# Two stages of a decoder trunk: the sixteen products with the upper weight parts of a tile ahead of its eight with the lower parts

### Which function is being tuned?

```python
xn = rmsnorm(x, norm1_g)
z = xn @ w_in + b_in                      # split into the inputs of four token mixers
...
gates = jax.nn.sigmoid(xn @ w_gate + b_gate).reshape(B, L, N_BRANCH, D_MODEL)
for i, o_br in enumerate((o_a, o_b, o_c, o_d)):
    merged = merged + gates[:, :, i] * (o_br @ w_branch[i])
x = x + merged @ w_out
g, up = jnp.split(rmsnorm(x, norm2_g) @ w_gate_up, 2, axis=-1)
x = x + (jax.nn.silu(g) * up) @ w_down
```

### Which lines change?

In z (apart from the first two tiles of the first layer, and from tile 7, which hands the slots of `x_hi` back) and in gate, TensorE waits for the block's `w_hi` at the start of a tile, takes the sixteen products with it, then waits for `w_lo` and takes the eight with that. The number of products, their operands and the signals to the other engines stay.

```diff
                 for t in range(0 if l else 2, NZ):
-                    wait_lo(pe, g0 + t)
                     bank_wait(pe, l, TZ + t)
+                    if t == C_TILES - 1:
+                        wait_lo(pe, g0 + t)
+                        for u in range(KC):
+                            mm = z_part(t, u)
+                            if u < KC - 1:
+                                mm.then_inc(xh_free, 1)
+                        mm.then_inc(blocks_done, 1)
+                        place[0] = t
+                        next(mix, None)
+                        continue
+                    pe.wait_ge(hi_done, g0 + t + 1)
                     for u in range(KC):
                         if t == 0:
                             pe.wait_ge(xl_done, x_part_at(l - 1, NX + u))
                         if t == C_TILES:
                             pe.wait_ge(xl_done, x_part_at(l, XN + u))
-                        mm = z_part(t, u)
-                        if t == C_TILES - 1 and u < KC - 1:
-                            mm.then_inc(xh_free, 1)
+                        hi_mm(ps[:, t % 2, 0:T], (g0 + t) % RING, u, x_hi[:, u, :], x_lo[:, u, :], u == 0)
+                    wait_lo(pe, g0 + t)
+                    for u in range(KC):
+                        mm = lo_mm(ps[:, t % 2, 0:T], (g0 + t) % RING, u, x_hi[:, u, :], u == KC - 1)
                     mm.then_inc(blocks_done, 1)
                     place[0] = t
                     next(mix, None)
 
                 for t in range(4 * KC):
-                    wait_lo(pe, g0 + G0 + t)
+                    pe.wait_ge(hi_done, g0 + G0 + t + 1)
                     bank_wait(pe, l, TG + t)
                     for u in range(KC):
-                        mm = split_mm(ps[:, t % 2, 0:T], (g0 + G0 + t) % RING, u, x_hi[:, u, :], x_lo[:, u, :], u == 0, u == KC - 1)
+                        hi_mm(ps[:, t % 2, 0:T], (g0 + G0 + t) % RING, u, x_hi[:, u, :], x_lo[:, u, :], u == 0)
+                    wait_lo(pe, g0 + G0 + t)
+                    for u in range(KC):
+                        mm = lo_mm(ps[:, t % 2, 0:T], (g0 + G0 + t) % RING, u, x_hi[:, u, :], u == KC - 1)
                     mm.then_inc(blocks_done, 1)
                     place[0] = G0 + t
                     next(mix, None)
```

### What does the profiler show before the change?

One profiled execution on the slowest core, in us unless ns is written; L12 is line 12 of the kernel. 1 busy time (PEld: TensorE's weight loads), 2 busy tenths in 40 slices (PEclk: granted clock), 3 DMA queues, 4 the chain that ended last, 5 costly groups with the idle time before them and its releaser, 6 DMA issues.

```text
span 1091.1 us, 20446 instructions
## 1 busy us (share of the span) xinstructions
PE 1081.3 (99%) x8539; PEld 1058.2 (97%) x8539; DVE 701.6 (64%) x1000; ACT 595.3 (55%) x894; POOL 454.0 (42%) x251
## 2 busy tenths in 40 slices
PE   9999999999999999999999999999999999999999
PEld 8999988999999999999999998999999999999998
DVE  7698789554875555555548956795367865555543
ACT  6665665677455444444446557657774464444431
POOL 2777655664642111101176876466737321111000
PEclk9999999999999999999999999999999999999999
DMA  8745443355555766555545454344545655555552
GB/s 268 277 157 182 141 152 121 117 156 154 160 173 193 210 204 187 169 167 167 181 152 158 142 179 152 126 136 136 155 138 171 193 176 185 159 159 167 180 168 86
DMA packets 62492, 181.51 MB, mean 166 GB/s; under 512 B 16416, under 2 KB 19232, under 8 KB 61728
## 3 DMA queue, kind: packets, MB, share of 16 engines
q1 hardware_dynamic: 61392, 176.07, 51.9%
q10 hardware_dynamic: 1008, 4.13, 1.1%
HBM read 174.94 MB, written 7.27 MB: 167 GB/s over the span
## 4 chain that ended last, share of the span: by engine, by line
PE 96%; ACT 2%; issue 1%; DMA 1%; DVE 1%; POOL 0%; SPq 0%; ACTq 0%; POOLq 0%
PE ps L437 30%; PE ps L442 30%; PE ps L438 29%; DMA x<-in_x 1%; PE ps L457 0%; PE ps L481 0%; PE ps L515 0%; PE ps L742 0%; PE ps L620 0%; PE ps L565 0%; ACT zg L1100 0%; PE ps L452 0%; PE ps L641 0%; ACT work L919 0%; DVE zg L1371 0%
## 5 line engine op out<-in xcount | busy, mean ns | idle before, releaser
L437 PE MATMUL ps<-x_hi,w_hi 128*128 128x288 f32 x1952 | 584.0, 299 | 4.6 <-ACT zg L911 2.9
L438 PE MATMUL ps<-x_lo,w_hi 128*128 128x288 f32 x1952 | 575.7, 295 | 0.0
L442 PE MATMUL ps<-x_hi,w_lo 128*128 128x288 f32 x1952 | 574.0, 294 | 0.0
L900 ACT ACTIVATE w_hi<-raw 128x1024 fp32r<-128x1024 f32 x314 | 326.0, 1052 | 144.7 <-PE ps L442 129.3
L1738 POOL TENSOR_TENSOR w_lo<-raw,w_hi 128x1024 fp32r<-128x1024 f32 x129 | 333.5, 2601 | 167.8 <-ACT w_hi L900 167.5
L437 PEld LDWEIGHTS ps<-x_hi,w_hi 128*128 128x128 f32 x1952 | 365.8, 187 | 11.7 <-issue 8.9
L442 PEld LDWEIGHTS ps<-x_hi,w_lo 128*128 128x128 f32 x1952 | 367.5, 188 | 0.0
L438 PEld LDWEIGHTS ps<-x_lo,w_hi 128*128 128x128 f32 x1952 | 366.6, 188 | 0.7
L1266 DVE TENSOR_TENSOR w_lo<-raw,w_hi 128x1024 fp32r<-128x1024 f32 x185 | 230.4, 1247 | 119.0 <-ACT w_hi L900 118.9
L1762 POOL TENSOR_TENSOR work<-work,rs 128x288 f32<-128x288 f32 x44 | 35.9, 815 | 238.0 <-ACT work L1227 238.0
L442 PE MATMUL ps<-h_hi,w_lo 128*128 128x288 f32 x352 | 104.4, 296 | 0.0
(11 more groups left out here) (244 smaller groups left out, 1059.7 us busy)
## 6 DMA issues: line engine op xcount, KB each, us to landing
raw<-in_w_up SPq DMA_DIRECT2D x88, 512.0 KB, 4.3
raw<-in_w_z SPq DMA_DIRECT2D x66, 512.0 KB, 3.6
raw<-in_w_gate SPq DMA_DIRECT2D x64, 512.0 KB, 3.5
raw<-in_w_branch SPq DMA_DIRECT2D x32, 512.0 KB, 3.5
raw<-in_w_down SPq DMA_DIRECT2D x32, 512.0 KB, 3.7
raw<-in_w_out SPq DMA_DIRECT2D x16, 512.0 KB, 3.5
raw<-in_w_down SPq DMA_DIRECT2D x16, 384.0 KB, 3.2
kv<-in_state ACTq DMA_DIRECT2D x2, 1024.0 KB, 5.0
```

The source lines that it names most:

```text
L437: pe.matmul(out, wh, rh, start=start, stop=False)
L438: pe.matmul(out, wh, rl, start=False, stop=False)
L442: return pe.matmul(out, w_lo[:, slot, u * UNIT:(u + 1) * UNIT], rh, start=False, stop=stop)
L900: act.activation(w_hi[:, slot, :], raw[:, slot, :], ACT.Copy).then_inc(hi_done, 1)
```

### How long did it take before?

| | before |
|---|---|
| time, median of 3 runs | 1092.81 us (1092.56 to 1092.82) |
| the profiled execution: its time, its span | 1092.95 us, 1091.1 us |
| granted TensorE clock | 1.00 |
| busy: PE, PEld | 1081.3 us (99%), 1058.2 us (97%) |
| busy: DVE, ACT, POOL | 701.6 us (64%), 595.3 us (55%), 454.0 us (42%) |
| chain that ended last: share of PE | 96% |
| L437, L438, L442 with `x_hi`, `x_lo`: count, mean of one | 1952 each; 299, 295, 294 ns |
| L900, `w_hi` of a block on ACT: count, mean | 314, 1052 ns |
| L1738, `w_lo` of a block on POOL: count, mean | 129, 2601 ns |
| L1266, `w_lo` of a block on DVE: count, mean | 185, 1247 ns |

### What did the forecast say?

The prediction took TensorE to bound z and gate; only the wait at tile 3 would go, and added waits would cost nothing: 1092.8 - 0.5 = 1092.3 us, range 1091.4 to 1093.4.

### Did it help?

The kernel needs nearly the same time, 0.18% more.

The changed kernel takes 1094.55 us (median of 20 runs), the kernel before 1093.03 us beside it (20 runs). By the medians the change makes the kernel slower by 1.52 us. The ratio estimated from all these runs is 1.0018, with a 95% interval of 1.0012 to 1.0024; that of the medians is 1.0014.

A forecast was written before the change was run, and what follows sets the result against it.

The forecast's parts named there:

- TensorE bounds z and gate, one product follows another every 0.13 us.: In z and gate: TensorE is busy nearly all the time at full clock; the change neither removes nor shortens a product.
- In tile 8 the product behind the wait takes 0.17 us to the next start instead of 0.13; 0.035 us is what a wait may cost.: Slower case, from tile 8 of z: 128 added waits cost 4.5 us, giving 1096.8 us; slower by over 0.2% had chance 0.09.
- The one wait for lower weights goes, 0.5 us.: Tile 3, first layer: 0.54 us lost waiting for lower weights; upper products first remove it, most kept, about -0.5 us.
- The output projection takes lower products in a row with a wait among them, so neither the order nor the wait costs anything.: Output projection of the kernel before: five starts in 0.66 us, 0.13 us each, so about 128 added waits cost nothing.

### Why was the prediction wrong?

**The main cause.** In tile 8 of z, counted from 0, TensorE is not the engine that sets the pace. This tile is the first on a freshly scaled input, whose chunks ScalarE and VectorE write one by one while tiles 7 and 8 run, and VectorE delivers one each 0.43 us. The last is there about 6.0 us after the start of tile 7, in whichever order TensorE takes its products. The old order had three products to do for each chunk as it came, 0.40 us of work that filled the 0.43 us, and three products behind the last. The new order has two for each chunk, waits for the rest of the 0.43 us, and keeps all eight products with the lower weights for the end: ten products instead of three stand behind the last chunk. That is seven more, 7 x 0.133 = 0.93 us, in each of two layers; measured from the last chunk to the next work are 0.65 us in the old order and 1.58 us in the new. The runs show it from both sides: with tile 8 alone put back to the old order the kernel took 1092.97 us, the time of before (1092.96 us); with tile 8 alone in the new order it took 1094.79 us. Putting one wait for the whole input in place of eight made the kernel slower, 1100.09 us, so that the waits themselves are not the cost, and 128 more waits for an input long written left the changed kernel's time at 1094.54 us.

**"TensorE bounds z and gate, one product follows another every 0.13 us."** This is the step that failed. It holds for tiles whose input lies ready, but was read from the share of busy time and from a stretch of such tiles around 100 us, and said of a stage with a tile of another kind. In its place the runs showed tile 8 held by VectorE at 0.43 us per chunk, and so a loss of 0.89 and 0.94 us in the two layers that the forecast put at nothing. The list of waits did not contradict it: it counts idle time between products, a product lasts 0.29 us in the trace, starts are 0.13 us apart, and so a wait of up to about 0.16 us (0.29 less 0.13) lies hidden under the product ahead. The Trainium skill, in "Perfetto Trace Analysis", section "Identifying the Most-Contended Engine", calls the busy share of products no good measure of how near TensorE is to its limit, since they are pipelined, and names the busy share of weight loads as one to use instead. The trace agrees: in tile 8 of the changed kernel products are busy for 4.38 of 4.38 us and weight loads for 3.37.

**"In tile 8 the product behind the wait takes 0.17 us to the next start instead of 0.13; 0.035 us is what a wait may cost."** The row was the right one and its reading was wrong. The 0.03 us are no price of a wait; they are what is left of VectorE's 0.43 us per chunk after three products of 0.133 us. With 128 more waits for an input long written, the starts behind them stayed 0.13 us apart. Read so, the row says what a new order with two products per chunk must do there. The forecast named tile 8 as a gauge for other tiles, and did not ask what the change does to tile 8.

**"The one wait for lower weights goes, 0.5 us."** Right in kind and nearly in size: tile 3 starts 0.52 us earlier relative to the tile ahead of it in the changed kernel's trace, 0.46 us with tile 8 put back. Most of it was not kept. With tile 8 put back some 0.27 us were lost again in small steps, whose cause is open, and at a mean clock of 1.000 the medians differ by 0.14 us (1092.78 against 1092.92 us).

**"The output projection takes lower products in a row with a wait among them, so neither the order nor the wait costs anything."** Nearly right for the tiles whose input lies ready: all 126 changed tiles but tile 8 together lost no more than the 0.27 us in the new order. It says nothing of a tile whose input still arrives.

**The sum.** +1.8 us for two tiles (0.885 + 0.936), -0.5 us at tile 3, +0.3 us in small steps: +1.6 us, and measured are 1.57 us at a mean clock of 1.000. The forecast was -0.5 us, 1092.3 us in all. It gave most of its chances to a change within 0.2%, and the ratio of 1.0018 is one; but that is a loss made where the forecast saw none, and that it stayed so small is luck, since only one tile of each layer is held up by its input in this way.

### What carries over to other kernels?

A reordering that costs nothing while all operands lie ready moves the end of a tile whose operands still arrive: count how many products stand behind the last arrival in either order. To find such tiles look at the code for waits inside a tile, and in the trace at the distances of starts, which show a pace (0.43 us for three products of 0.133 us) where the list of waits shows nothing. Where only one tile of a stage is of that kind, it can keep its own order; here that took away the loss, but won nothing against the kernel before (1092.97 against 1092.96 us).

### What did the runs show of the hardware that was not expected?

With one wait for the whole input of tile 8 in place of eight, an idle time of TensorE of 2.80 us was followed by a stretch at a granted clock of 0.50, that is 1.2 GHz, in both layers of the profiled execution; from the start of tile 8 to the next work 4.73 us passed in the first layer instead of the 3.2 us of 24 products at full clock. Two of the four executions of that kernel had a mean clock of 1.000, so the clock does not seem to fall each time; their idle times are in no trace.

The changed kernel's profiled execution shows such a stretch far from tile 8 (windows; columns as in those of tiles 7 and 8):

```profile
163.00:167.00 4.00, 2.53 (x64) 1.84 (x63) 3.90 (x11) 1.57 (x4) 0.00 (x0) 1.00 0.19 77
167.00:170.50 3.50, 3.50 (x16) 3.50 (x16) 3.45 (x12) 1.98 (x3) 2.78 (x2) 0.51 0.00 0
```

TensorE was busy for 2.53 of the 4.00 us before it. In the profiled execution of the kernel before it was busy for the same 2.53 of those 4.00 us, and the clock stayed at 1.00. The stretch set the work behind it back by 1.5 us, as much as the change did; the difference of the two profiled spans, 3.1 us, is thus no measure of the change. What decides which executions have one stays open: a mean clock below 1.000 was seen in 8 of 27 executions of the kernel before and in 7 of 20 of the changed one, but in none of 11 with the new order in tile 8 alone and none of 10 with the 128 added waits.

At half clock the starts were 0.24 us apart and at full clock 0.133 us, less than a factor of two. The Trainium skill, "TensorE: Matmul & The Clock Gate", section "Wait — 56ns, not 53.3ns?", gives the distance of back-to-back products as the columns divided by the clock, at full clock with about 2.5 ns added; for 288 columns that would be an estimate of 0.240 us and 0.1225 us. The first agrees with the trace and the second does not: here, where every product loads its own weights, it is 0.133 us.
